# Dense projections in plain F32, one product per tile pair, with weights used in nine landing slots

## The chip, the cores and the metric

The kernel runs on one core of a Trainium2 chip, as one launch. The metric is device time in microseconds, the median of several executions. A profiled execution gives a page and a trace. In both, PE is the matrix engine (TensorE), PEld its weight loads, DVE the VectorE, ACT the ScalarE, POOL the GpSimd engine, and SP the engine that issues nearly all weight DMAs. "L2021" is line 2021 of the kernel.

## The reference

256 tokens and 256 context rows of width 1024, all in float32, go through three blocks:

- Two mixer layers with modulation: `a` is grouped-query attention with axial rotary positions (16 heads, 4 key heads), `b` is a neighbourhood attention with a position bias. Each has an input projection (`a_in` 1024 to 2560, `b_in` 1024 to 4096) and an output projection (`a_out`, `b_out`).
- Two transformer layers on the 256 tokens: `qkv0`, stick-breaking attention `s`, `o0`, a dense SwiGLU of hidden width 2816; then `qkv1`, causal attention `m` with a distance bias, and `o1`.
- A mixture of eight SwiGLU experts of hidden width 3584, two for each token, and a last norm.

Cut to the kind of product that the change touches:

```python
px = hx @ w_in                       # a_in, b_in; hc @ w_in for the context rows
yx = (o * jax.nn.silu(z)) @ w_out    # a_out, b_out
qkv = jnp.einsum('bsd,de->bse', h, w_qkv)
hid = jax.nn.silu(h @ w1) * (h @ w3)
y = hid @ w2
```

## The kernel before

**Units of weight.** All dense weights are cut into units of 1 MB (128 partitions by 2048 elements of F32). A list `units` holds them in order of use; SP walks through that list, waits until the landing slot of a unit is free, and issues one DMA (`load_unit`, L721). There are three landing slots, `raw` (`NRAW` = 3), and six places more for units 3 to 8 alone. The 98 units of the projections are "whole" units; the other 24 are modulation weights, which TensorE multiplies straight from the slot where they land (L2043).

**Split.** A whole unit is not used where it lands. ScalarE copies it into `w_hi` (L844), whose type is `fp32r`, a reduced form of F32; VectorE then writes the rest, `w_lo = raw - w_hi` (L1244), in the same type. There are three slots of each (`NSPLIT` = 3). `lo_ready` counts finished splits: TensorE waits on it before it uses a unit, and SP waits on it before it loads another unit into the `raw` slot. `split(upto)` stands at many places in the streams of ScalarE and VectorE, between evacuations, softmax steps and norms, each time for as many units as are to be ready by then.

The activations are split as well: the normalised rows into `h_hi` and `h_lo` (L904 and L1358, for the late norms L914 and L1318), the gated attention outputs through `gated_half` into `attended(0, ...)` and `attended(1, ...)` (the second at L1428, L1471, L1534), and the hidden rows of the SwiGLU into `hid_hi` and `hid_lo` (L1138, L1730).

**Three products.** `three` makes a product of two split operands out of three matmuls that add up in one PSUM bank:

```python
nc.tensor.matmul(out_, a_hi, b_hi, start=start, stop=False)         # L2021
nc.tensor.matmul(out_, a_hi, b_lo, start=False, stop=False)         # L2022
return nc.tensor.matmul(out_, a_lo, b_hi, start=False, stop=stop)   # L2023
```

The stationary operand is 128 by 128. The moving one has 512 columns (weights move over a tile of tokens, or two sets of 256 rows over the weights) or 256 columns (the 256 tokens over the weights). `half_group` walks through the four chunks of one unit for one PSUM bank; `out_pair` is the same for `b_out`, `o0` and `o1`, where each pair of heads is multiplied as soon as it is gated; `ff_out` and the loop after it are the SwiGLU.

**Order.** The order on each engine is written by hand: start, norm `n0`, `a_in` with modulation units between its blocks, attention `a`, `a_out`, norm `n1`, `b_in`, attention `b` (with the last block of `b_in` and `b_out` in its rounds), norm `n2`, `qkv0`, attention `s` (with the rest of `qkv0` and `o0` in its rounds), norm `n3`, the SwiGLU, norm `n4`, `qkv1`, attention `m` (likewise), the router, and the experts. Attention, the norms' transposes with `diag` (L2073), the spreading of a gate row (L2347), the modulation units and all expert products (L2581, L2588) already are plain F32 matmuls; the trace shows each of these as two records on PE.

**Experts.** SP streams 48 expert units for each visit of an expert through a ring of 16 slots of 1 MB (`load_expert_unit`, L757): three in `ring_t`, four in `ring_h`, three in `raw`, and six in `ring_w`, which lies over `w_hi` and `w_lo`. The first 16 are issued at the end of the dense part: slots 7 to 9 as the last splits are done (`lo_ready`), slots 10 to 15 after the last dense product.

Of the kernel before, what the change touches and what calls it, by code (L numbers as in the profile page):

```python
# [14 lines left out]
P = 128  # L15
D = 1024
CH = D // P
TOK = 256
# [11 lines left out]
NRAW, NSPLIT = 3, 3  # L30
NFIRST = 6
# [68 lines left out]
def build(nc, A, out):  # L100
# [92 lines left out]
    whole_units = [n for n in range(NS) if n not in {unit_at[f"mod{l}", c, half] for l, blocks in MODS for c in blocks for half in range(2)}]  # L193

    def splits_before(n):

        return sum(m < n for m in whole_units)

    def beyond(m, n):

        return whole_units[min(splits_before(m + 1) + n, len(whole_units)) - 1] + 1

# [67 lines left out]
    def units_ready(st, i):  # L270

        name, out = filled[st]
        done = unit_at[name, QKV_ORDER[1], 1] + 1
        for j in range(i + 1):
            for _, pos, half, k in fill(st, j):
                if k == blocks_of[name][pos] - 1:
                    done = step_unit(name, pos, half) + 1
            if (PAIRS // 2 - 1, 1) in pairs_at(j):
                done = unit_at[out, 1, 0] + 1
        return done + 3  # L280

    def units_by(st, j):

        if (PAIRS // 2 - 1, 1) in pairs_at(j, 0):
            return unit_at[filled[st][1], 1, 1] + 1
        return units_ready(st, j - 1)

# [4 lines left out]

    def b_units_by(j):

        return at["b_out"] + 1 + sum(j >= r for r in (4, 8, 13, 16))
# [6 lines left out]
    with top:  # L302
# [35 lines left out]
        with ExitStack() as ring_place:  # L338

            ring_w = sb("ring_w", [P, 2 * NSPLIT, UW], F32, ring_place)  # L340
        w_hi = sb("w_hi", [P, NSPLIT, UW], F32R)
        w_lo = sb("w_lo", [P, NSPLIT, UW], F32R)
# [7 lines left out]
        h_hi = sb("h_hi", [P, CH, 2 * TOK], F32R, ahead)  # L350
        h_lo = sb("h_lo", [P, CH, 2 * TOK], F32R, ahead)
# [25 lines left out]
        with ExitStack() as attended_place:  # L377

            att_b_hi = sb("att_b_hi", [P, PAIRS, TOK], F32R, attended_place)
            att_b_lo = sb("att_b_lo", [P, PAIRS, 2 * TOK], F32R, attended_place)  # L380
# [7 lines left out]
        with ExitStack() as attended_place:  # L388

            att_hi = sb("att_hi", [P, PAIRS, TOK], F32R, attended_place)  # L390
            att_lo = sb("att_lo", [P, PAIRS, TOK], F32R, attended_place)
# [9 lines left out]
        hid_hi = sb("hid_hi", [P, 2, 512], F32R, lay_2)  # L401
        hid_lo = sb("hid_lo", [P, 2, 512], F32R, lay_2)
# [112 lines left out]
        def split_slot(n):  # L515

            return splits_before(n) % NSPLIT

        def unit_view(ring, n, a):
            return ring[:, split_slot(n), :].rearrange("p (a n) -> p a n", a=a)  # L520


# [3 lines left out]
        def raw_place(n):  # L526

            return n if n < NRAW else n - NFIRST

        def raw_unit(n):  # L530

            if NRAW <= n < NRAW + NFIRST:
                k = n - NRAW
                return first_h[:, k, :] if k < 1 else first_q[:, k - 1, :]
            return raw[:, raw_place(n) % NRAW, :]

        def raw_landed(n):
            if NRAW <= n < NRAW + NFIRST:
                return first_landed[n - NRAW], 16
            return landed[raw_place(n) % NRAW], 16 * (raw_place(n) // NRAW + 1)  # L540

        def raw_unit_before(n):

            before = raw_place(n) - NRAW
            return before if before < NRAW else before + NFIRST
# [2087 lines left out]
```

## Time and profile before

| | |
|---|---|
| median of three runs | 1859.58 us (1859.01 to 1862.31) |
| the profiled execution | 1861.32 us |
| its span, first to last instruction | 1859.5 us |
| busy: PE, PEld | 1734.7 us (93%), 1107.8 us (60%) |
| busy: DVE, ACT, POOL | 650.2 us (35%), 531.0 us (29%), 66.1 us (4%) |
| moved by DMA | 501.45 MB |

The span is read in two parts. Up to about 1009 us lies the dense part: projections, attention, norms, router. From there to the end lie the experts. A matmul's record on PE includes its filling and draining, so that records of back-to-back matmuls overlap: the time that a matmul costs is the step from its start to the start of the next one, not its length.

### The profile page before, as it was taken

To read this page: it belongs to the slowest core of one execution; us is meant where nothing else is said; L and a number is where in the kernel's file an instruction comes from. 1 tells how busy PE (TensorE), PEld (TensorE's weight loads), DVE (VectorE), ACT (ScalarE), POOL (GpSimd) and SP (SyncE) were. 2 spreads that over 40 slices of the span, in tenths; PEclk is the share of its full clock that TensorE was granted. 3 is DMA by queue.
4 is the path that set the end of the run, shared out by engine and by line. 5 is a ranking of instruction groups with operands and counts; after the bars stand their busy time and mean duration, and the time that the engine had idled before them with its cause. 6 is when DMAs were issued, how large, how long until landed. Compare 5 with 4: busy or idle time off the path is not lost.

```text
span 1859.5 us, 39347 instructions
## 1 busy us (share of the span) xinstructions
PE 1734.7 (93%) x17299; PEld 1107.8 (60%) x17299; DVE 650.2 (35%) x1122; ACT 531.0 (29%) x920; POOL 66.1 (4%) x64
## 2 busy tenths in 40 slices
PE   6999998999989989999988999999999999988886
PEld 3776667786668779998866454434435354423323
DVE  3664855235776765556664001010000100000001
ACT  3435834334555644334452000001000010000001
POOL 0120000011200000000001000000000000000000
PEclk9999999999999999999999999999999999999999
DMA  8362014754425735556539999999999999999996
GB/s 330 135 227 91 2 69 154 211 172 87 81 76 166 189 114 193 192 182 201 184 111 366 328 419 421 411 425 412 425 413 423 381 401 424 412 426 414 424 423 273
DMA packets 166930, 501.45 MB, mean 270 GB/s; under 512 B 27000, under 2 KB 54048, under 8 KB 150384
## 3 DMA queue, kind: packets, MB, share of 16 engines
q1 hardware_dynamic: 163824, 491.82, 70.6%
q0 software_dynamic: 1888, 6.62, 1.1%
q8 instruction: 136, 2.23, 0.5%
q10 hardware_dynamic: 1056, 0.57, 0.1%
q14 instruction: 26, 0.21, 0.0%
HBM read 496.84 MB, written 2.12 MB: 268 GB/s over the span
## 4 chain that ended last, share of the span: by engine, by line
PE 69%; issue 13%; DVE 6%; ACT 5%; DMA 4%; SPq 2%; POOL 1%; ACTq 0%; POOLq 0%; DVEq 0%
PE bank L2588 21%; PE bank L2021 10%; PE bank L2023 10%; PE bank L2022 10%; PE bank L2581 8%; DMA ring_t<-in_e_w 2%; PE bank L2180 2%; SPq L757 2%; ACT w_hi L844 1%; DVE w_lo L1244 1%; DMA ring_h<-in_e_w 1%; PE bank L2205 1%; PE bank L2219 1%; PE bank L2043 1%; PE bank L2534 1%
## 5 line engine op out<-in xcount | busy, mean ns | idle before, releaser
L1244 DVE TENSOR_TENSOR w_lo<-raw,w_hi 128x2048 fp32r<-128x2048 f32 x98 | 224.2, 2290 | 194.6 <-ACT w_hi L844 194.6
L2021 PE MATMUL bank<-h_hi,w_hi 128*128 128x256 f32 (+1 forms) x864 | 261.4, 303 | 4.4 <-DVE w_lo L1244 3.2
L2022 PE MATMUL bank<-h_lo,w_hi 128*128 128x256 f32 (+1 forms) x864 | 258.2, 299 | 0.0
L2023 PE MATMUL bank<-h_hi,w_lo 128*128 128x256 f32 (+1 forms) x864 | 258.2, 299 | 0.0
L844 ACT ACTIVATE w_hi<-raw 128x2048 fp32r<-128x2048 f32 x98 | 186.9, 1910 | 158.0 <-PE bank L2023 107.4
L2588 PE MATMUL bank<-ring_w,xe 128*32 128x512 f32 (+1 forms) x1920 | 187.6, 540 | 11.1 <-DMA ring_w<-in_e_w 11.1
L2021 PEld LDWEIGHTS bank<-h_hi,w_hi 128*128 128x128 f32 x864 | 165.4, 191 | 13.6 <-DVE w_lo L1244 5.2
L2022 PEld LDWEIGHTS bank<-h_lo,w_hi 128*128 128x128 f32 x864 | 165.5, 192 | 5.5 <-issue 0.2
L2023 PEld LDWEIGHTS bank<-h_hi,w_lo 128*128 128x128 f32 x864 | 165.3, 191 | 5.0
L1873 DVE TENSOR_TENSOR act_f<-act_s,bank 128x512 f32<-128x512 f32 (+1 forms) x40 | 22.7, 617 | 403.5 <-PE bank L2588 403.5
L2588 PEld LDWEIGHTS bank<-ring_w,xe 128*32 128x32 f32 x1920 | 60.9, 110 | 135.6 <-issue 105.2
L2588 PE MATMUL bank<-ring_h,xe 128*32 128x384 f32 (+1 forms) x1280 | 126.7, 541 | 5.3 <-DMA ring_h<-in_e_w 5.3
L1186 ACT ACTIVATE act_t<-bank 128x512 f32<-128x512 f32 (+1 forms) x40 | 19.2, 544 | 360.1 <-PE bank L2534 360.1
L2021 PE MATMUL bank<-w_hi,h_hi 128*128 128x512 f32 x288 | 115.2, 400 | 0.4 <-DVE h_lo L1358 0.4
L2023 PE MATMUL bank<-w_hi,h_lo 128*128 128x512 f32 x288 | 112.3, 390 | 0.0
L2022 PE MATMUL bank<-w_lo,h_hi 128*128 128x512 f32 x288 | 112.2, 390 | 0.0
L2588 PE MATMUL bank<-ring_t,xe 128*32 128x512 f32 (+1 forms) x960 | 96.0, 541 | 6.6 <-DMA ring_t<-in_e_w 5.9
L2588 PE MATMUL bank<-raw,xe 128*32 128x512 f32 (+1 forms) x960 | 94.9, 540 | 6.6 <-DMA raw<-in_e_w 6.6
L2588 PEld LDWEIGHTS bank<-ring_h,xe 128*32 128x32 f32 x1280 | 39.7, 110 | 81.9 <-issue 67.5
L2581 PE MATMUL bank<-ring_w,act_t 128*32 128x256 f32 x1440 | 80.8, 380 | 5.4 <-DMA ring_w<-in_e_w 5.4
L1179 ACT ACTIVATE act_s<-bank 128x512 f32<-128x512 f32 (+1 forms) x40 | 19.2, 543 | 223.9 <-PE bank L2588 223.9
L2581 PE MATMUL bank<-ring_h,act_t 128*32 128x256 f32 x1280 | 73.2, 381 | 1.6 <-DMA ring_h<-in_e_w 1.6
(344 smaller groups left out, 2165.2 us busy)
## 6 DMA issues: line engine op xcount, KB each, us to landing
ring_w<-in_e_w SPq DMA_DIRECT2D x72, 1024.0 KB, 16.3
ring_h<-in_e_w SPq DMA_DIRECT2D x64, 1024.0 KB, 17.5
ring_t<-in_e_w SPq DMA_DIRECT2D x48, 1024.0 KB, 17.2
raw<-in_e_w SPq DMA_DIRECT2D x40, 1024.0 KB, 17.7
ring_w<-in_e_w SPq DMA_DIRECT2D x48, 768.0 KB, 13.2
raw<-in_w SPq DMA_DIRECT2D x33, 1024.0 KB, 5.1
raw<-in_w_qkv SPq DMA_DIRECT2D x24, 1024.0 KB, 5.1
ring_h<-in_e_w SPq DMA_DIRECT2D x32, 768.0 KB, 16.7
```

The source lines that it names most:

```text
L757: sp.dma_start(dst, src).then_inc(x_landed[n % RING], 16)
L844: nc.scalar.activation(w_hi[:, split_slot(m), :], raw_unit(m), ACT.Copy).then_inc(hi_ready, 1)
L1179: ins = nc.scalar.activation(act_s[:, t, 0:width], bank[t][:, 0:width], ACT.Silu)
L1186: ins = nc.scalar.activation(hidden_place(p, t), bank[3 + t][:, 0:width], ACT.Copy)
L1244: nc.vector.tensor_tensor(w_lo[:, split_slot(m), :], raw_unit(m), w_hi[:, split_slot(m), :].bitcast(F32), ALU.subtract).then_inc(lo_ready, 1)
L1873: ins = nc.vector.tensor_tensor(act_f[:, t, 0:width], act_s[:, t, 0:width], bank[3 + t][:, 0:width], ALU.mult)
L2021: nc.tensor.matmul(out_, a_hi, b_hi, start=start, stop=False)
L2022: nc.tensor.matmul(out_, a_hi, b_lo, start=False, stop=False)
L2023: return nc.tensor.matmul(out_, a_lo, b_hi, start=False, stop=stop)
L2180: return nc.tensor.matmul(bank[b][part, c0:c0 + nk], query_operand(st, h, q0)[:, part], key_operand(st, h, k0, nk), start=start, stop=stop)
L2581: ins = nc.tensor.matmul(result_bank(t, last)[b * TILE:(b + 1) * TILE, :], turned_hidden(p, local, t), w[:, i * D + b * TOK:i * D + (b + 1 ...
L2588: ins = nc.tensor.matmul(bank[t if kind == 1 else 3 + t][g * TILE:(g + 1) * TILE, 0:width], xe[:, c, t * TILE:(t + 1) * TILE], w[:, g * wi ...
```

## The change

Both operands of a dense projection stay F32, and each product of three matmuls becomes one matmul. The splits go, of weights, norms, gated outputs and hidden rows, with their tiles and semaphores. Weights are used where they land: the freed space makes nine landing slots (`NRAW` = 9), and SP waits for the last matmul that used a slot (`wait_used`) instead of for its split. The normalised rows are written once, even chunks by VectorE and odd ones by ScalarE. Gated outputs go straight into the place of the queries (`q_b`, `q_2`; in `a` into `h`). Nine of the 16 ring slots of the experts are now the landing slots, each loaded as its last dense unit is used.

```diff
-NRAW, NSPLIT = 3, 3
-NFIRST = 6
+NRAW = 9
+FIRST_AT, NFIRST = 3, 6
...
-        h_hi = sb("h_hi", [P, CH, 2 * TOK], F32R, ahead)
-        h_lo = sb("h_lo", [P, CH, 2 * TOK], F32R, ahead)
+        h = sb("h", [P, CH, 2 * TOK], F32, ahead)
...
-            if s < 10:
-                return raw[:, raw_place(NS - 10 + s) % NRAW, :]
-            return ring_w[:, s - 10, :]
+            return raw[:, raw_place(NS - RING + s) % NRAW, :]
...
                 if n >= NRAW + NFIRST:
-
-                    m = raw_unit_before(n)
-                    if m in whole_units:
-                        sp.wait_ge(lo_ready, splits_before(m + 1))
-                    else:
-                        wait_used(sp, m)
+                    wait_used(sp, raw_unit_before(n))
...
-            for m in range(7, 10):
-                sp.wait_ge(lo_ready, splits_before(NS - 9 + m))
-                load_expert_unit(m, 0)
-            sp.wait_ge(product, len(group_engine))
-            for m in range(10, RING):
+            for m in range(7, RING):
+                wait_used(sp, NS - RING + m)
                 load_expert_unit(m, 0)
...
-                    act.wait_ge(*raw_landed(m))
-                    if splits_before(m) >= NSPLIT:
-                        wait_used(act, whole_units[splits_before(m) - NSPLIT])
-                    nc.scalar.activation(w_hi[:, split_slot(m), :], raw_unit(m), ACT.Copy).then_inc(hi_ready, 1)
...
-                    dve.wait_ge(hi_ready, splits_before(m + 1))
-                    nc.vector.tensor_tensor(w_lo[:, split_slot(m), :], raw_unit(m),
-                                            w_hi[:, split_slot(m), :].bitcast(F32), ALU.subtract).then_inc(lo_ready, 1)
...
-                for c in range(CH):
+                for c in range(1, CH, 2):
                     act.wait_ge(*reached(st, "transposed", c + 1))
-                    nc.scalar.activation(h_hi[:, c, 0:TOK], late_turned(c), ACT.Copy, scale=late_gain(st, c)).then_inc(stage_sem["h_hi"], 1)
+                    nc.scalar.activation(h[:, c, 0:TOK], late_turned(c), ACT.Copy, scale=late_gain(st, c)).then_inc(stage_sem["h_odd"], 1)
...
-                        gate(p, mixed_home(p), gated_half(p)).then_inc(stage_sem["gated"], 1)
+                        gate(p, mixed_home(p), attended(st, p)).then_inc(stage_sem["gated"], 1)
...
                 if i == 0:
-                    pe.wait_ge(lo_ready, splits_before(m + 1))
+                    pe.wait_ge(*raw_landed(m))
...
-                        ins = three(b[:], h_hi[:, k, cols], h_lo[:, k, cols], hi[:, c, :], lo[:, c, :], first_, last_)
+                        ins = nc.tensor.matmul(b[:], h[:, k, cols], w[:, c, :], start=first, stop=last)
...
-                        ins = three(b[:, 0:form[2]], hi[:, c, cols], lo[:, c, cols], h_hi[:, k, 0:form[2]], h_lo[:, k, 0:form[2]],
-                                    first_, last_)
+                        ins = nc.tensor.matmul(b[:, 0:form[2]], w[:, c, cols], h[:, k, 0:form[2]], start=first, stop=last)
```

`out_pair`, `ff_out` and the SwiGLU loop change in the same way, and every `split(...)` call in the streams of ScalarE and VectorE is taken out.

## Rows read from the trace of the kernel before

**Rows 1.** The page, first part: busy time, share, instructions.

```profile
PE 1734.7 (93%) x17299; PEld 1107.8 (60%) x17299; DVE 650.2 (35%) x1122; ACT 531.0 (29%) x920; POOL 66.1 (4%) x64
```

**Rows 2.** Busy time by stage: stretch, its length, each engine, clock, DMA, GB/s.

```profile
20.00:160.00 140.00, 136.07 (x714) 104.34 (x707) 77.89 (x139) 52.84 (x70) 19.42 (x15) 1.00 0.59 209
160.00:248.00 88.00, 80.43 (x1111) 51.64 (x1110) 68.63 (x172) 71.45 (x196) 0.00 (x0) 1.00 0.02 8
248.00:432.00 184.00, 176.98 (x1007) 148.49 (x1005) 65.42 (x64) 60.40 (x71) 12.54 (x9) 0.98 0.53 163
432.00:672.00 240.00, 217.39 (x1843) 166.21 (x1843) 162.96 (x275) 134.62 (x241) 17.19 (x12) 0.99 0.46 117
672.00:862.00 190.00, 188.88 (x1332) 176.38 (x1331) 111.39 (x93) 82.47 (x69) 0.69 (x1) 1.00 0.55 178
862.00:1009.00 147.00, 133.22 (x1098) 113.63 (x1097) 89.47 (x202) 66.72 (x135) 7.93 (x15) 0.95 0.58 213
1009.00:1859.00 850.00, 796.35 (x10184) 346.13 (x10184) 70.66 (x157) 58.03 (x132) 8.11 (x8) 1.00 0.99 402
```

**Rows 3.** Groups of PE instructions, shapes apart: first matmul of each three.

```profile
L2021 PE MATMUL bank<-h_hi,w_hi 128*128 128x256 f32 x736 | 211.3, 287 | 4.4 <-DVE w_lo L1244 3.2 <-DVE q L1342 1.2
L2021 PE MATMUL bank<-w_hi,h_hi 128*128 128x512 f32 x288 | 115.2, 400 | 0.4 <-DVE h_lo L1358 0.4
L2021 PE MATMUL bank<-h_hi,w_hi 128*128 128x512 f32 x128 | 50.1, 392 | 0.0
L2021 PE MATMUL bank<-w_hi,hid_hi 128*128 128x512 f32 x88 | 34.9, 396 | 0.0
L2021 PE MATMUL bank<-w_hi,att_hi 128*128 128x512 f32 x64 | 27.5, 429 | 0.0
L2021 PE MATMUL bank<-w_hi,att_b_hi 128*128 128x512 f32 x32 | 13.6, 426 | 1.5 <-DVE w_lo L1244 0.8 <-DVE att_b_lo L1471 0.7
```

**Rows 4.** Timeline of PE in `a_out` and the SwiGLU: start, length, instruction.

```profile
289.93 0.39 PE L2021 MATMUL bank<-w_hi,h_hi 128*128 128x512 f32 x1
...
290.61 0.39 PE L2021 MATMUL bank<-w_hi,h_hi 128*128 128x512 f32 x1
...
719.81 0.39 PE L2021 MATMUL bank<-w_hi,hid_hi 128*128 128x512 f32 x1
...
722.61 0.28 PE L2021 MATMUL bank<-h_hi,w_hi 128*128 128x256 f32 x1
...
726.91 0.28 PE L2021 MATMUL bank<-h_hi,w_hi 128*128 128x256 f32 x1
```

**Rows 5.** Timeline of PE: plain F32 matmuls, two records each.

```profile
385.45 0.59 PE L2347 MATMUL bank<-gate_row,gate_sel 128*128 128x512 f32 x1
...
386.74 0.59 PE L2347 MATMUL bank<-gate_row,gate_sel 128*128 128x512 f32 x1
...
1103.72 6.66 PE L2581 MATMUL bank<-raw,act_t 128*32 128x256 f32 x120
```

**Rows 6.** What PE waited for, 20 to 1009 us: total, times, longest.

```profile
PE bank L2295 <- ACT prob_t L1032: 7.8, 4, 4.2
PE bank L2073 <- DVE diag L1312: 5.5, 2, 5.0
...
PE bank L2021 <- DVE w_lo L1244: 4.0, 4, 1.7
...
PE bank L2073 <- DVE h_lo L1358: 3.0, 5, 1.3
PE bank L2090 <- DVE h_lo L1318: 3.0, 3, 2.0
```

**Rows 7.** The chain that ended last, 20 to 1009 us, by line.

```profile
by line: PE bank L2021 19.0%; PE bank L2023 18.4%; PE bank L2022 18.4%; issue 6.3%; PE bank L2180 4.0%; ACT w_hi L844 2.5%; DVE w_lo L1244 2.4%; PE bank L2205 1.9%; PE bank L2219 1.8%; PE bank L2043 1.6%; PE bank L2310 1.2%; PE bank L2236 1
```

**Rows 8.** What SP's queue waited for, whole span.

```profile
SPq L721 <- DVE w_lo L1244: 749.0, 91, 94.8
```

**Rows 9.** Timeline of SP: the last loads of the experts' first 16.

```profile
993.32 3.27 SPq L757 DMA_DIRECT2D ring_w<-in_e_w  x6
```

More of the change, by code:

```diff
@@ L605, in build @@
                    "diag": {st: norm_tiles[st] for st in whole}}
[L606 to L608 removed]
+        signals["transposed"] = {st: CH for st in whole}
+        for role in ("h_even", "h_odd"):
+            signals[role] = {st: CH // 2 for st in whole}
         for role in ("root_spread", "root_kept"):
@@ L1226, in _ @@
         def _(dve):
-            state = {"split": 0}
             last_count = {}
@@ L1642, in _ @@
                     ins.then_inc(sem("a_qk_done"), 1)
-                    split(min(state["split"] + 1, beyond(unit_at["a_in", cb, 1], 3) if tt >= TT else ahead_to))
             def gate_a(p, b, o):
@@ L1654, in _ @@
             residual("a_out", "a", 4, lambda t: t // TT)
-            norm("n1", 4, lambda c, w: gain[:, 1, c, w:w + 1], lambda c, w: mod[:, 1, c, w:w + 1], last_unit["a_out"], None,
-                 lambda: split(beyond(last_unit["a_out"], 2)))
-            for pos in range(7):
-                split(beyond(step_unit("b_in", pos, 1), 2))
-                if pos == 4:
-                    add_gates(4, 6)
+            norm("n1", 4, lambda c, w: gain[:, 1, c, w:w + 1], lambda c, w: mod[:, 1, c, w:w + 1], last_unit["a_out"])
+            add_gates(4, 6)
             def gate_bx(p, b, o):
@@ L2143, in linear @@
                         for i, f in enumerate(forms(cb)):
-                            half_group(name, cb, half, i, f, reached(st, "h_lo", CH) if st and cb == 0 and half else None)
+                            half_group(name, cb, half, i, f, st if cb == 0 and i == 0 else None)
                             if between:
@@ L2165, in out_pair @@
                 if p % 4 == 0:
-                    pe.wait_ge(lo_ready, splits_before(m + 1))
-                pe.wait_ge(*reached(st, "out_lo", p + 1))
-                hi, lo = unit_view(w_hi, m, 4), unit_view(w_lo, m, 4)
+                    pe.wait_ge(*raw_landed(m))
+                pe.wait_ge(*reached(st, "gated", p + 1))
+                w = unit_view(m, 4)
                 for t in range(TT):
-                    tok = slice(t * P, (t + 1) * P)
-                    ins = three(bank[(g0 + cb * TT + t) % 4][:], attended(0, st, p)[:, tok], attended(1, st, p)[:, tok], hi[:, p % 4, :], lo[:, p % 4, :],
-                                p == 0, p == PAIRS - 1)
+                    ins = nc.tensor.matmul(bank[(g0 + cb * TT + t) % 4][:], attended(st, p)[:, t * P:(t + 1) * P], w[:, p % 4, :],
+                                           start=p == 0, stop=p == PAIRS - 1)
                     if p == PAIRS - 1:
@@ L2356, in _ @@
             for i in range(4):
-                half_group("a_in", 0, 0, i, ("rows", i), None, "n0" if i == 0 else None)
+                half_group("a_in", 0, 0, i, ("rows", i), "n0" if i == 0 else None)
                 if i == 0:
@@ L2364, in _ @@
             for i in range(4):
-                half_group("a_in", 0, 1, i, ("rows", i), None, "n0" if i == 0 else None)
+                half_group("a_in", 0, 1, i, ("rows", i), "n0" if i == 0 else None)
             def turn_a(cb):
@@ L2432, in ff_out @@
                             n = slice(half * 512, (half + 1) * 512)
-                            ins = three(bank[4 + 2 * t + half][:], hid_hi[:, j % 2, tok], hid_lo[:, j % 2, tok], hi[:, c, n], lo[:, c, n],
-                                        j == 0 and c == 0, j == HF - 1 and c == 1)
+                            ins = nc.tensor.matmul(bank[4 + 2 * t + half][:], hid_f[:, j % 2, tok], w[:, c, n],
+                                                   start=j == 0 and c == 0, stop=j == HF - 1 and c == 1)
                         if j == HF - 1 and (t, half) != (1, 1):
```

311 lines of the change are left out of this document (63 added, 248 removed).

## The prediction, as made before the changed kernel was run

> **What bounds the kernel now.** I began with the page's busy times: PE is busy in 93% of the span, DVE in 35% and ACT in 29% [rows 1]. An average over stages decides nothing, so the next view was the busy time by stage [rows 2]. The reader is to see three kinds of stage. From 20 to 160 us (`a_in`), 248 to 432 us (`a_out` and most of `b_in`) and 672 to 862 us (the SwiGLU) PE idles 3.9, 7.0 and 1.1 us: its own work sets the pace. In the attention stages (160 to 248, 432 to 672, and 862 to 1009 with the router) it idles 7.6, 22.6 and 13.8 us. That is 56.0 us of idle time in 989 us. From 1009 us on, the experts keep the DMA engines at a share of 0.99 and 402 GB/s, for 850 us.
>
> Then the chain of waits from 20 to 1009 us [rows 7]: 55.8% of it is the three matmuls of the projections, 2.5% the ScalarE copy `w_hi` and 2.4% the VectorE subtraction `w_lo`, together 4.9% of 989 us, 48.5 us. So the splits are on the chain in places, but what mostly stands there is the matmuls. The list of what PE waited for agrees in size: 4.0 us on `w_lo`, 3.0 us and 3.0 us on the two forms of `h_lo` [rows 6]. SP waited 749.0 us on `w_lo` before it loaded a unit [rows 8], which looks large; but only a load that lands late costs anything, and a PE that idles 56.0 us has not been waiting for weights.
>
> **The price of a product before.** A record's length does not count here, the step from start to start does. The counts are 736 products with 256 moving columns and 288 + 128 + 88 + 64 + 32 = 600 with 512 [rows 3]. In `a_out` one product of three matmuls takes 290.61 - 289.93 = 0.68 us; in the SwiGLU four take 722.61 - 719.81 = 2.80 us, 0.70 us each, and twelve with 256 columns take 726.91 - 722.61 = 4.30 us, 0.358 us each [rows 4]. I put 0.68 us on the 416 products whose operands are normalised rows or those of `a_out`, and 0.70 us on the other 184: 282.9 + 128.8 = 411.7 us. The 736 narrow ones take 263.5 us. Sum: 675.2 us of PE.
>
> **The price of a plain product.** The trace has plain F32 matmuls, and each stands as two records. With a 128 by 128 stationary tile and 512 columns the only case is the spreading of a gate row: from the first to the fourth of its records are 386.74 - 385.45 = 1.29 us, 0.43 us a record, 0.86 us a product [rows 5]. For 256 columns and a full stationary tile there is no row. The nearest has 256 columns, with four narrow tiles side by side: 120 records in 6.66 us are 30 steps; without the 0.38 us that the last record needs to drain it is 6.28 us over 29 steps, 0.217 us a step and 0.433 us for the two of one product [rows 5]. From below, half of the 512 column price is 0.43 us; from above, four single matmuls at a third of 0.358 us make 0.48 us [rows 4]. I take 0.433 us, since it is a step of the very kind and width.
>
> So the 600 wide products go from 411.7 to 600 x 0.86 = 516.0 us, the 736 narrow ones from 263.5 to 736 x 0.433 = 318.7 us. PE gets 834.7 - 675.2 = **159.5 us more** to do. Three matmuls become one instruction, but that one costs 1.2 to 1.26 times the three. The weight loads don't change this: on PEld they overlap the matmuls before and after.
>
> The Trainium skill has a rule for this, in "FP8 and Floating Point Precision", section "TensorE Precision Notes": a true F32 product takes four passes through the array (high and low parts, each with each), where three reduced ones would leave out the product of the two low parts. Taken as four thirds of the 675.2 us, an estimate from that page gives 225 us more, not 159.5. The rows agree on the direction and on a smaller amount: two records at 0.43 us stand against four steps of 0.227 us, 0.91 us.
>
> **What is removed.** On PE's path: the waits on the low parts, 4.0 + 3.0 + 3.0 = 10.0 us [rows 6], all gone, because a norm's chunk, a weight unit and a gated output now need one step in place of three. Off PE: every unit's copy and subtraction, on engines that were busy in 78 of 140 us or less in the projection stages and 163 of 240 us in the busiest attention stage [rows 2]. In the attention stages a split delays the softmax steps queued behind it on ScalarE and VectorE, and PE waits for those, as with the 7.8 us on `prob_t` [rows 6]. Of the 56.0 us of idle time, 10.0 are the low parts, and 5.5 us wait for the norm's `diag`, behind statistics that the change does not touch [rows 6]; that leaves 40.5 us. The least that goes is nothing, as PE's own steps could simply be that far apart from softmax latency; the most is all. I take half, 20 us: the 48.5 us of splits on the chain [rows 7] say that much of it hangs on them, and the wait that then ends last is the softmax chain itself (scores, maximum, exponent, turn), which stays. Gain: **30 us**. Its upper bound is 10.0 + 48.5 = 58.5 us, if the whole of the splits on the chain comes back.
>
> **What is moved.** Loads: with nine slots SP runs further ahead. It waits in the order of its list, and behind it stand the bias loads, then the experts; those waits are the same as before, and each unit is loaded no later than before, since the ninth unit back is free long before the third unit back is split. Cost nothing; its cover is the projections that run meanwhile, at DMA shares of 0.46 to 0.59 [rows 2]. If that cover were gone, the longest wait of this kind would be one 1 MB load, 5 us at 213 GB/s [rows 2], and it would stand ahead of one unit.
>
> The experts' first 16 loads: nine go as their dense units are used, where six went after the last dense product, at 993.32 us [rows 9]. At the 402 GB/s of that stage [rows 2] six units take 16 us, so they landed about when the experts began, at 1009 us. Landing earlier frees nothing, as the ring has 16 slots before and after and the next load waits for PE's use of the first unit. I cost it at nothing; the bound on the gain is those 16 us. The experts' 850 us move as a block.
>
> **Sum.** The profiled execution took 1861.3 us, 1.8 us more than its span of 1859.5 us and 1.7 us above the median of the runs shown. 1861.3 + 159.5 - 30 = 1990.8 us; less 1.7 us for the median, **1989 us**. That is 7.0% slower.
>
> **Rivals.**
>
> *More comes back.* PE's records overlap, so that a wait shorter than a record's drain is not idle time in any view, and the splits were on the chain more than PE's idle time tells. For it: the 48.5 us [rows 7]. Against it: the projection stages, which hold most of the products, idle 12.0 of 514 us [rows 2]. With the full 58.5 us: 1960 us.
>
> *A narrow product costs four single steps.* Nothing in the trace shows 256 columns against a full stationary tile in plain F32; each pass might keep the step of a single matmul, 0.12 us. Then the narrow products cost 0.48 us: 736 x 0.047 = 35 us more, 2024 us. Against it: at 512 columns the same reckoning would give 0.91 us and the rows show 0.86 us [rows 4, 5]. With 0.91 us at 512 columns too it is 600 x 0.05 = 30 us more again, 2054 us. That last case is what the rule of the Trainium skill, "FP8 and Floating Point Precision", section "TensorE Precision Notes", makes of this kernel if each of the four passes goes at the pace of a single matmul.
>
> *Faster: a plain record has a lower price in a long run.* The row of 0.43 us comes from two products between others. If plain records in a row, with the next weights loaded meanwhile, took the step of a single matmul (0.227 and 0.12 us), the products would cost 600 x 0.454 + 736 x 0.24 = 449 us in place of 675.2 us, and with the 30 us the time would be about 1604 us. The change wins from the point where the two kinds of record fall under some 0.36 and 0.18 us. Against it: the experts' 29 steps in a row at 0.217 us [rows 5].
>
> *No change.* The products stay off the path because weights arrive late anyway: SP's 749.0 us [rows 8]. It would need PE idle time of some 160 us, and there is 56.0 us [rows 2]. This gives 1860 us and has next to no chance.
>
> **How the numbers follow.** A measurement of this kernel tells about 0.2% from no change. Forecast (1968 to 2015 us, from all of the idle time but the 5.5 us gone to little gained): 0.78. More comes back (1945 to 1968 us): 0.08. Four steps (2015 to 2060 us): 0.09. Faster: 0.03. No change: 0.02. Slower holds the first three, 0.95. The range leaves out the far half of each neighbour, the faster case and no change: 1955 to 2024 us.
>
> **What would show it.** In the changed profile: two records for a projection's product, 0.43 us apart at 512 columns and near 0.217 us at 256; PE's busy time up by some 140 us in the dense part, and experts that begin near 1009 + 130 = 1139 us and last 850 us; stages `a_in` and SwiGLU longer by 160 x 0.18 = 29 us and 11 x (8 x 0.16 + 32 x 0.075) = 40 us; no wait of PE on a landed weight; PE idle in the attention stages down to about half. Wrong would be a record step far from 0.43 or 0.217 us, waits of PE on `raw`, or attention stages that get shorter by more than their products grow.

## The result

The changed kernel takes **1979.1 us** (median of four runs, 1978.8 to 1980.5) against 1860.9 us for the kernel before on the same chip. The ratio is 1.0635, with a 95% interval of 1.0617 to 1.0654: 6.4% slower. The prediction was 1989 us with a range of 1955 to 2024 us.

The profiled execution took 1978.9 us with a span of 1976.8 us. The experts begin at 1128.1 us in place of 1009.0 us and last 848.7 us in place of 850.5 us. So the whole difference arises in the dense part, which got 119.1 us longer. It has two terms: at the steps read below the products cost 157.7 us more, and 38.6 us come back elsewhere.

### The profile page after: what moved, and what is told of

Same layout as the page of the kernel before. It is cut to its first block, busy times and chain, and to the rows that moved or that the text cites. A ratio compares the mean times of both kernels' runs of the same rounds, so it can differ in the third digit from the quotient of the medians.

```text
span 1976.8 us, 36118 instructions
## 1 busy us (share of the span) xinstructions
PE 1880.8 (95%) x15963; PEld 1008.2 (51%) x15963; DVE 392.5 (20%) x944; ACT 317.8 (16%) x742; POOL 60.1 (3%) x64
## 4 chain that ended last, share of the span: by engine, by line
PE 67%; issue 9%; DMA 3%; SPq 2%; DVE 1%; ACT 1%; POOL 0%; POOLq 0%; ACTq 0%; DVEq 0%
PE bank L2351 19%; PE bank L1897 11%; PE bank L2215 8%; PE bank L2344 7%; PE bank L1895 6%; PE bank L1934 4%; PE bank L2196 4%; DMA ring_t<-in_e_w 2%; SPq L701 2%; PE bank L1943 2%; DMA ring_h<-in_e_w 1%; PE bank L1999 1%; PE bank L2027 1%; PE bank L2297 1%; PE bank L2073 1%
## 5 line engine op out<-in xcount | busy, mean ns | idle before, releaser
L2351 PE MATMUL bank<-raw,xe 128*32 128x384 f32 (+1 forms) x2880 | 280.3, 540 | 17.3 <-DMA raw<-in_e_w 17.2
L1897 PE MATMUL bank<-h,raw 128*128 128x256 f32 (+1 forms) x1024 | 281.1, 433 | 0.0
L1895 PE MATMUL bank<-raw,h 128*128 128x512 f32 x544 | 238.4, 594 | 0.0
L1897 PEld LDWEIGHTS bank<-h,raw 128*128 128x128 f32 x1024 | 192.4, 190 | 81.6 <-issue 63.1
L2351 PEld LDWEIGHTS bank<-raw,xe 128*32 128x32 f32 x2880 | 91.7, 110 | 203.7 <-issue 162.7
L1895 PEld LDWEIGHTS bank<-raw,h 128*128 128x128 f32 x544 | 101.6, 190 | 123.7 <-issue 123.6
L2215 PE MATMUL bank<-h,raw 128*128 128x256 f32 x704 | 153.8, 379 | 0.0
L2215 PEld LDWEIGHTS bank<-h,raw 128*128 128x128 f32 x704 | 133.6, 190 | 21.9 <-issue 4.3
L2344 PE MATMUL bank<-raw,act_t 128*32 128x256 f32 x2240 | 125.6, 380 | 7.4 <-DMA raw<-in_e_w 7.2
L2344 PEld LDWEIGHTS bank<-raw,act_t 128*32 128x32 f32 x2240 | 71.5, 110 | 57.8 <-DMA raw<-in_e_w 10.4
L2351 PEld LDWEIGHTS bank<-ring_h,xe 128*32 128x32 f32 x1280 | 39.6, 110 | 80.7 <-issue 67.2
L2196 PE MATMUL bank<-raw,hid_f 128*128 128x512 f32 x176 | 77.2, 592 | 0.0
```

Of the source, the lines that this page charges most:

```text
L1895: ins = nc.tensor.matmul(b[:], h[:, k, cols], w[:, c, :], start=first, stop=last)
L1897: ins = nc.tensor.matmul(b[:, 0:form[2]], w[:, c, cols], h[:, k, 0:form[2]], start=first, stop=last)
L2196: ins = nc.tensor.matmul(bank[4 + 2 * t + half][:], hid_f[:, j % 2, tok], w[:, c, n], start=j == 0 and c == 0, stop=j == HF - 1 and c == 1)
L2215: ins = nc.tensor.matmul(bank[g % 4][:, i * TOK:(i + 1) * TOK], w[:, c, f], h[:, c, 0:TOK], start=c == 0, stop=c == CH - 1)
L2344: ins = nc.tensor.matmul(result_bank(t, last)[b * TILE:(b + 1) * TILE, :], turned_hidden(p, local, t), w[:, i * D + b * TOK:i * D + (b + 1 ...
L2351: ins = nc.tensor.matmul(bank[t if kind == 1 else 3 + t][g * TILE:(g + 1) * TILE, 0:width], xe[:, c, t * TILE:(t + 1) * TILE], w[:, g * wi ...
```

## The profile after

The page's busy times, against [rows 1]: PE has 146 us more to do with 1336 instructions fewer, while DVE and ACT lose 258 and 213 us of work, little of which had stood in PE's way (35.6 us by experiment 2).

```profile
PE 1880.8 (95%) x15963; PEld 1008.2 (51%) x15963; DVE 392.5 (20%) x944; ACT 317.8 (16%) x742; POOL 60.1 (3%) x64
```

The busy time by stage, with the boundaries at the same events as in [rows 2] (stretch, its length, busy time of PE, PEld, DVE, ACT and POOL, clock, DMA share, GB/s):

```profile
20.00:185.50 165.50, 164.07 (x565) 76.50 (x558) 46.76 (x123) 26.14 (x52) 19.41 (x15) 1.00 0.51 185
185.50:272.00 86.50, 80.45 (x1103) 50.32 (x1103) 62.91 (x156) 64.55 (x179) 0.00 (x0) 1.00 0.11 38
272.00:490.60 218.60, 213.59 (x719) 121.30 (x717) 19.34 (x38) 23.84 (x46) 9.68 (x9) 0.98 0.40 123
490.60:742.00 251.40, 243.06 (x1588) 142.14 (x1588) 110.03 (x234) 91.07 (x199) 14.10 (x12) 1.00 0.46 120
742.00:969.50 227.50, 227.11 (x894) 168.03 (x894) 27.68 (x44) 12.21 (x20) 0.70 (x1) 1.00 0.48 155
969.50:1128.00 158.50, 151.52 (x901) 102.86 (x899) 51.74 (x174) 38.32 (x109) 7.93 (x15) 0.97 0.47 177
```

The lengths are to be compared stage by stage: 140 became 165.5 us in `a_in` (+25.5), 88 became 86.5 in attention `a` (-1.5; it has hardly any projection in it), 184 became 218.6 (+34.6), 240 became 251.4 (+11.4), the SwiGLU's 190 became 227.5 (+37.5), and 147 became 158.5 (+11.5). PE's idle time, length less busy, went from 56.0 to 28.2 us, and most of that in the two stretches with attentions `b`, `s` and `m`: from 22.6 to 8.3 us and from 13.8 to 7.0 us.

The groups of PE by shape, against [rows 3]; these are the three largest rows of the projections. Each product has two records, so that 768 and 704 records are the 736 narrow products; the 544 are 272 of the 600 wide ones, whose other rows have the same length:

```profile
L1895 PE MATMUL bank<-raw,h 128*128 128x512 f32 x544 | 238.4, 594 | 0.0
L1897 PE MATMUL bank<-h,raw 128*128 128x256 f32 x768 | 170.5, 380 | 0.0
L2215 PE MATMUL bank<-h,raw 128*128 128x256 f32 x704 | 153.8, 379 | 0.0
```

The chain, 820 to 885 us, in the SwiGLU. It is nothing but matmuls, one after the other, so that its pieces divided by their counts are the steps for which [rows 5] had to stand in:

```profile
by line: PE bank L2215 66.1%; PE bank L2196 34.3%
...
821.49 13.81 PE bank L2215 x64
835.30 6.87 PE bank L2196 x16
842.17 13.81 PE bank L2215 x64
855.98 6.87 PE bank L2196 x16
```

A record with 256 columns takes 13.81 / 64 = 0.2158 us, one with 512 columns 6.87 / 16 = 0.4294 us. All products: 1200 x 0.4294 + 1472 x 0.2158 = 832.9 us, where 834.7 us were predicted.

What PE waited for from 20 to 1128 us, against [rows 6]. No row has a landed weight (before, 1.1 us in two waits), and what is left are statistics, norm chunks and the softmax:

```profile
PE bank L1842 <- DVE diag L1172: 5.7, 2, 5.0
PE bank L1858 <- DVE h L1180: 2.4, 2, 2.0
PE bank L1943 <- DVE k L1200: 2.2, 4, 0.6
PE bank L2249 <- DVE facts L1574: 1.9, 1, 1.9
PE bank L1968 <- ACT prob_t L877: 1.9, 5, 0.9
```

SP's timeline at the end of the dense part, against [rows 9]: nine of the experts' first units are issued from 1090.59 us on. The experts begin at 1128.1 us, 7.7 us after the router's gather (`pick`) starts; before it was 6.3 us, with less of that stretch at half clock (a granted clock of 0.69 against 0.56). In the first 30 us of the experts PE waits for no weight in either kernel, so that landing earlier was worth nothing, as predicted.

```profile
1088.53 2.01 SPq L701 DMA_DIRECT2D ring_h<-in_e_w  x4
1090.59 20.79 SPq L701 DMA_DIRECT2D raw<-in_e_w  x9
```

## Experiments

In the words of the diffs below, the changed kernel is "after". A stage's time is taken from one profiled execution each, from its first score matmul to the first matmul of what follows; that of `m` runs to the router's gather and so has the router's norm and logits in it, 9.3 us before and 9.4 us in "after". "Half clock" is a granted clock of 0.50, 1.2 in place of 2.4 GHz.

**1. Splits kept, product plain** (`e1_splits_kept`). The kernel before with one edit; the low parts are still made and waited for, but left out of the result:

```diff
-                nc.tensor.matmul(out_, a_hi, b_hi, start=start, stop=False)
-                nc.tensor.matmul(out_, a_hi, b_lo, start=False, stop=False)
-                return nc.tensor.matmul(out_, a_lo, b_hi, start=False, stop=stop)
+                return nc.tensor.matmul(out_, a_hi.bitcast(F32), b_hi.bitcast(F32), start=start, stop=stop)
```

> The kernel before with all its splits, copies and waits, in which each product of three matmuls is one plain F32 matmul of the two high parts (the low parts are left out of the result, though still made). Theory (two terms that add: products cost PE 158 us more, splits gone give 39 us back): products alone, so 1861 + 158 = 2019 us less whatever longer products cover; 1995 to 2020 us, and PE idle of 40 to 56 us ahead of the experts. Rival (the 39 us come from the nine landing slots and from loads, not from the splits): also near 2018 us, but with PE idle where it waits on landed weights. Rival (longer products cover the splits by themselves, so that taking splits away gave nothing): 1979 us, as the changed kernel.

Measured: 1998.6 us, ratio 1.0730 (1.0710 to 1.0749); the experts begin at 1147.1 us. So with plain products the splits, and whatever else the change does, cost 1998.6 - 1979.1 = 19.5 us (18 us by the two ratios, 19.0 us by the start of the experts). The products alone raise the start of the experts by 138.1 us, not by the 157.7 us that PE does more. The waits show why: they are the same as in [rows 6], but shorter, on `prob_t` 5.0 in place of 7.8 us and on `w_lo` 1.0 in place of 4.0 us. None is for a landed weight, which answers the rival of the loads. The windows give 1127.10 - 1087.54 = 39.6 us of idle PE, where it was 56.0 us:

```profile
PE bank L2293 <- ACT prob_t L1032: 5.0, 4, 2.8
...
PE bank L2071 <- DVE h_lo L1358: 2.8, 4, 1.3
PE bank L2088 <- DVE h_lo L1318: 2.6, 2, 2.0
...
PE bank L2021 <- DVE w_lo L1244: 1.0, 2, 0.5
```

```profile
20.00:1147.10 1127.10, 1087.54 (x5764) 662.98 (x5755) 576.40 (x943) 470.14 (x781) 56.83 (x52) 0.99 0.43 136
```

**2. Three matmuls, nothing split** (`e2_three_unsplit`). "After", with each product as three matmuls in the reduced type; activations are written in that type by their own step, and fixed tiles (`fixed`, and `future` in `out_pair`) stand for all weights, which are loaded but left out:

```diff
+            def reduced(out_, a, b, start, stop):
+                nc.tensor.matmul(out_, a, b, start=start, stop=False)
+                nc.tensor.matmul(out_, a, b, start=False, stop=False)
+                return nc.tensor.matmul(out_, a, b, start=False, stop=stop)
...
-                        ins = nc.tensor.matmul(b[:, 0:form[2]], w[:, c, cols], h[:, k, 0:form[2]], start=first, stop=last)
+                        ins = reduced(b[:, 0:form[2]], fixed[:, 0:P], h[:, k, 0:form[2]].bitcast(F32R), first, last)
```

> The changed kernel with three reduced matmuls for each product as before, but with no splits at all: weights are replaced by a fixed tile of the reduced type (they land as usual and are left out of the result), activations are rounded once. Routing follows other numbers, so that the experts may take another number of visits: what counts is the time up to the first expert product, 1009 us before and 1128 us in the changed kernel. Theory (two terms that add): 1128 - 158 = 970 us. Rival (splits were hidden, the change's give-back comes from longer products covering softmax waits): near 1009 us. Rival (the landing slots are too late for faster products): over 1000 us, with PE waiting on landed weights.

Measured: the experts begin at 973.4 us, 35.6 us before those of the kernel before, 154.7 us before those of "after". (Its total, 2146 us, says nothing: other numbers route tokens to more visits of experts.) This is the other half of the same account: with three matmuls the splits cost 35.6 us, with plain products 19. PE idles 953.40 - 924.67 = 28.7 us in this kernel, as long as in "after", and waits for no landed weight:

```profile
20.00:973.40 953.40, 924.67 (x7104) 758.45 (x7097) 318.84 (x763) 255.70 (x603) 52.37 (x52) 0.99 0.50 161
```

So some 28 us of idle time belong to norms and softmax at either price of a product, and the splits added 27 us to it with three matmuls, 11 us with plain products.

**3. A single matmul in the reduced type** (`e4_one_reduced`). The same with `return nc.tensor.matmul(out_, a, b, start=start, stop=stop)` alone; two thirds of each product are left out as well.

> As the run with three reduced matmuls for each product and no splits, but with a single one (weights replaced by the fixed tile, all low parts left out). Theory (PE sets the pace of the dense part): the products fall from 675 to 225 us, so the time up to the first expert product falls from about 970 us by up to 450 us; the part of it that does not come back shows what bounds next, in the attention stages softmax on DVE and ACT, in the projections the loads at 5 us a unit. Expected 560 to 680 us. Rival (something else than PE sets the pace of the projections): over 800 us.

Measured in a single execution: the experts begin at 636.4 us, within the range expected. Taking 450 us (two thirds of 675.2) off PE brings the start of the experts forward by 337 us only; PE idles 616.4 - 504.0 = 112.4 us there, 19.5 us of it in waits for landed weights, and the trace has 78.5 us of half clock up to the experts, where experiment 2 has 13.7 us. So PE sets the pace at the prices of both kernels here and over a good part of the way down to this one; but attention `a`, with hardly any projection in it, takes 79.6 us in this run as in experiment 2.

**4. Fewer landing slots** (`e3_six_slots`, `e7_seven_slots`, `e8_eight_slots`). "After" with a smaller ring in the dense part; the other slots idle until the experts load:

```diff
-            return raw[:, raw_place(n) % NRAW, :]
+            return raw[:, raw_place(n) % DENSE, :]
```

> The changed kernel with six landing slots for the dense part in place of nine (six is the number of units that the kernel before could hold ahead of PE, three landed and three split). Theory: loads are no term of the sum; 1979 us within 0.2%. Rival (nine slots gave part of the 39 us): 1985 to 2000 us with PE waiting on landed weights.

> The changed kernel with seven landing slots in the dense part (the other two idle until the experts load). With nine the time is 1979 us, with six 2004.6 us: 16.9 us of waits on modulation units that had not landed, up to the first attention, and clock dips after them. Theory: the slots hold units that are landing, waiting, or in use until their last product, and the list needs a certain number ahead of a modulation unit; with seven the first stage is still late, by about two thirds of the 25 us: 1990 to 1998 us. Rival: six was just below a threshold and one slot more covers the landing of a unit altogether: 1979 to 1983 us.

> The changed kernel with eight landing slots in the dense part. Theory: a last part of the waits on modulation units stays, 1983 to 1988 us. Rival: eight are enough and nine bring nothing: 1979 us within 0.2%.

Measured: 2004.6 us (1.0759, 1.0738 to 1.0780) with six, 1980.9 us (1.0637, 1.0620 to 1.0654) with seven, 1978.9 us (1.0627, 1.0610 to 1.0644) with eight. My theory was wrong all three times: six slots are not enough (and cost more than the rival's 1985 to 2000 us), and seven already are, so that neither the seventh nor the eighth leaves a part of the waits. In the six-slot kernel PE waits for modulation units, 16.9 us in four waits, and the first of these places can be read off two timelines. First PE (with the clock by windows below it), then SP:

```profile
PE bank L1814 <- DMA raw<-in_w_mod: 16.9, 4, 4.4
```

```profile
95.35 1.04 PE L1814 MATMUL bank<-raw,silu_c 128*4 128x512 f32 x8
100.51 1.16 PE L1814 MATMUL bank<-raw,silu_c 128*4 128x512 f32 x8 [4.12 <-DMA raw<-in_w_mod]
```

```profile
93.00:100.00 7.00, 3.39 (x14) 0.87 (x12) 0.00 (x0) 0.60 (x1) 0.00 (x0) 1.00 0.49 157
100.00:105.00 5.00, 4.49 (x25) 3.52 (x26) 2.16 (x6) 2.33 (x4) 0.00 (x0) 0.66 1.05 407
```

```profile
81.72 14.10 SPq L667 DMA_DIRECT2D raw<-in_w_mod  x2
95.86 1.05 SPq L667 DMA_DIRECT2D raw<-in_a_w_in  x2
```

Between two blocks of `a_in` PE multiplies a pair of modulation units in 2 us. The second load of that pair hangs on the slot of an `a_in` unit that is in use until PE is done with it, just before the pair; it is issued some 14 us after the first (the row of SP covers both) and lands after PE has come to it. The 4.1 us of idle time are followed by a stretch at half clock. In "after", with nine slots, the two loads of a pair go out within 5.0 or 0.9 us:

```profile
42.53 5.00 SPq L665 DMA_DIRECT2D raw<-in_w_mod  x2
...
94.18 0.92 SPq L665 DMA_DIRECT2D raw<-in_w_mod  x2
```

The experts begin 23.6 us later than in "after". The waits are 16.9 us of it. Up to the experts the clock in the traces stands at half for 30.7 us against 17.1 us; if PE works all through the 13.6 us more, half of them is lost, 6.8 us (an estimate), and the two make up the 23.6 us.

**5. Where the splits cost** (`e9_outputs_unsplit`, `e10_weights_high_only`, `e11_all_off`), and **can a complete kernel be spared them** (`e5_copy_on_gpsimd`, `e6_subtract_on_gpsimd`, `e12_every_other_on_gpsimd`). All six start from the kernel before. The last three keep all low parts and move work of 24 weight units (those of the rounds of attentions `s` and `m`; in the last one every other of them) to GpSimd. This is the edit for the copies; for the subtractions GpSimd waits for `hi_ready` and writes `w_lo`:

```diff
+            for m in pool_units["s"]:
+                pool.wait_ge(*raw_landed(m))
+                wait_used(pool, whole_units[splits_before(m) - NSPLIT])
+                nc.gpsimd.tensor_copy(w_hi[:, split_slot(m), :], raw_unit(m)).then_inc(hi_pool, 1)
```

> The kernel before, with one change: the copies to w_hi of the 24 units that are used in the rounds of attention s and of attention m (the last eight of qkv0 and the four of o0, and the same of qkv1 and o1) go from ScalarE to GpSimd, which is idle there. Measured so far: without any split the kernel with three matmuls passes attention s in 94.1 us in place of 101.4 us, and attention m in 100.6 us in place of 109.7 us, 16.4 us together. Theory: these are split steps that stand between softmax steps on ScalarE and VectorE, half of them ScalarE's copies (24 at 1.92 us, 46 us of ScalarE); attention s and m each get 3 to 4 us shorter, and the time is about 1854 us, below both kernels. Rival 1: the 16 us hang on the low parts of the gated outputs or on VectorE's subtractions, and not on the copies: 1861 us within 0.2%. Rival 2: GpSimd takes 5 us or more for a copy of 128 by 2048 (it takes 1.6 us for 128 by 512 where it adds the position bias) or slows VectorE, so that units are split late: PE waits on w_lo, 1865 us or more.

> The same for the other half of the split: for these 24 units the subtraction to w_lo goes from VectorE (24 at 2.28 us, 55 us) to GpSimd; ScalarE keeps the copies. Theory: attention s and m get 4 to 5 us shorter each, about 1852 us, below both kernels. Rival 1: 1861 us within 0.2%, if VectorE's share is not what PE waited for. Rival 2: GpSimd needs 4 x 1.6 = 6.3 us or more for a unit, and PE uses up a unit of o0 in 8 x 0.68 = 5.4 us, so that PE waits on w_lo in the rounds with o0 and o1, 4 units each: 1865 to 1885 us.

Measured: 1863.2 us with the copies moved (1.0001, 0.9992 to 1.0010), 1876.4 us with the subtractions moved (1.0079, 1.0065 to 1.0093). The first is where rival 1 put it, but not for its reason: the table below has `m` 4.7 us shorter and `s` 5.2 us longer, and the two cancel. The second is where rival 2 put it, with 8.0 us of PE's waits on GpSimd's `w_lo`. The next three were made on this; the expectation of the first takes the cancelled sum for "nothing".

```diff
-                        gate(p, bank[O_BANK[st][0]][:, 0:TOK], gated_half(p)).then_inc(stage_sem["gated"], 1)
+                        gate(p, bank[O_BANK[st][0]][:, 0:TOK], attended(0, st, p)).then_inc(stage_sem["gated"], 1)
...
-                    if m not in whole_units:
+                    if m not in whole_units or m in of_pool:
...
-                    pe.wait_ge(lo_ready, splits_before(m + 1))
+                    pe.wait_ge(*split_done((lo_ready, None), m))
```

> The kernel before, in which the gated outputs of attentions b, s and m (8 pairs of heads each) are written once, by the gate itself, in the reduced type: ScalarE's copy and VectorE's subtraction of each pair are gone, PE waits for the gate alone, and the third matmul of b_out, o0 and o1 takes the weight's low part a second time. So the low parts of these outputs are left out; the number of matmuls is the same. Moving ScalarE's copies of 24 weight units to GpSimd brought nothing (1.0001, interval 0.9992 to 1.001), so the 24 us that the splits cost in these three attention stages (7.3, 7.3 and 9.1 us, from the kernel without splits) hang on something else. Theory: the gated outputs' three steps in a row, through two engines and back; this run then gets back half of it or more, 10 to 20 us: 1842 to 1852 us. Rival: they hang on VectorE's subtractions of the weights, which stand in the same queue as the maxima and the scaling of the softmax: under 4 us here, 1858 to 1862 us.

> The kernel before without VectorE's subtraction to w_lo for the 24 units of the rounds of attention s and m (55 us of VectorE): ScalarE still copies, PE and SP wait for the copy, and the matmul that took the weight's low part takes the activation's low part a second time. So the low parts of these units are left out. Theory of the outputs: under 4 us come back, 1858 to 1862 us. Rival, the subtractions: most of the 16.4 us of attention s and m, 1846 to 1853 us.

> All three together: outputs of b, s and m unsplit, no w_lo for the 24 units, their copies on GpSimd; low parts are left out as in the two runs before. In attention s and m no split step stands on ScalarE or VectorE any more, in b only those of weights. If the 24 us are made of these steps, attention s and m pass in about 94 and 101 us, and with b the time is 1838 to 1845 us. If single removals bring little and this brings all of it, the steps cover for one another, and the wait that ends last is the other one each time; if this too stays near 1855 us or above, the 24 us come from somewhere else, for example from the half clock stretches.

Measured: 1855.9 us (0.9969, 0.9959 to 0.9979), 1849.9 us (0.9939, 0.9926 to 0.9953), 1843.4 us (0.9903, 0.9888 to 0.9918). All are under 1% from the kernel before, though clear of its noise. Times of the three attention stages in us:

| kernel | b | s | m |
|---|---|---|---|
| before | 106.5 | 101.4 | 109.7 |
| three matmuls, nothing split | 99.2 | 94.1 | 100.6 |
| outputs of b, s, m unsplit | 103.3 | 98.2 | 109.0 |
| no subtraction for the 24 units | 106.5 | 98.2 | 102.3 |
| both, and the 24 copies on GpSimd | 103.5 | 95.4 | 101.0 |
| copies on GpSimd | 106.3 | 106.6 | 105.0 |
| subtractions on GpSimd | 106.7 | 115.7 | 109.8 |
| every other subtraction on GpSimd | 106.8 | 110.8 | 114.9 |
| "after" | 108.6 | 109.8 | 116.3 |

Of the 16.4 us that splits cost in `s` and `m`, VectorE's subtractions of weights make 3.2 + 7.4 = 10.6 us and the outputs 3.2 + 0.7 = 3.9 us; with the copies off ScalarE too it is 6.0 + 8.7 = 14.7 us, so these copies add next to nothing once the other two are gone, at least as they are here, on GpSimd. The theory of the outputs expected 10 to 20 us and saw 6.4 us (3.2 of them in `b`), its rival under 4 us: neither range was met, and the subtractions were the larger part in `s` and `m`. The parts add up, they do not cover for one another.

What the subtractions cost is seen in what PE waits for from attention `s` to the experts, first in the kernel before, then without them. The waits on the weight itself make 2.9 us of the difference; those on the evacuation `k`, which stands in VectorE's queue, and on the softmax's `prob_t` make 6.0 us:

```profile
PE bank L2295 <- ACT prob_t L1032: 7.8, 4, 4.2
PE bank L2180 <- DVE k L1339: 4.5, 4, 1.4
PE bank L2021 <- DVE w_lo L1244: 3.2, 3, 1.7
```

```profile
PE bank L2314 <- ACT prob_t L1041: 4.1, 4, 1.3
PE bank L2199 <- DVE k L1348: 2.2, 4, 0.6
...
PE bank L2037 <- DVE w_lo L1253: 0.3, 1, 0.3
```

**6. Every other subtraction on GpSimd** (`e12_every_other_on_gpsimd`), the last try at a complete kernel below both:

> The kernel before, complete, with VectorE's subtraction moved to GpSimd for every other one of the 24 units (12 units, 27 us of VectorE). With all 24 moved the kernel got slower, as GpSimd took 4.65 us for a subtraction and PE waited for it; with the subtractions left out attention s and m got 10.6 us shorter. Theory: a unit in two leaves GpSimd twice the time for each, PE no longer waits on it, and half of the 10.6 us comes back: 1855 to 1859 us, faster than before by 0.2 to 0.4%, with every low part kept. Rival: what counts is the latency of the single subtraction (4.65 in place of 2.29 us) where a unit is split just in time; then PE still waits at some of the 12, and the time is 1861 to 1868 us.

Measured: 1873.2 us, ratio 1.0055 (1.0041 to 1.0069). Both ranges were missed. The rival had the sign, but the latency of the subtraction is not all of it. The groups of POOL and VectorE show the subtraction on GpSimd at 4.6 us (half of the 12, those of `s`), and `att_lo` at 1176 ns where the kernel before (last line) has 422 ns for the same 16 instructions. The timeline of POOL, VectorE and PE then shows one such place, and the windows the clock:

```profile
L1981 POOL TENSOR_TENSOR w_lo<-raw,w_hi 128x2048 fp32r<-128x2048 f32 x6 | 28.1, 4682 | 87.9 <-ACT w_hi L855 87.9
...
L1545 DVE TENSOR_TENSOR att_lo<-work,att_hi 128x256 fp32r<-128x256 f32 x16 | 18.8, 1176 | 9.7 <-ACT att_hi L1035 9.7
...
L1534 DVE TENSOR_TENSOR att_lo<-work,att_hi 128x256 fp32r<-128x256 f32 x16 | 6.7, 422 | 9.7 <-ACT att_hi L1024 9.7
```

```profile
606.60 4.63 POOL L1981 TENSOR_TENSOR w_lo<-raw,w_hi 128x2048 fp32r<-128x2048 f32 x1 [11.72 <-ACT w_hi L855]
...
607.70 3.82 DVE L1545 TENSOR_TENSOR att_lo<-work,att_hi 128x256 fp32r<-128x256 f32 x1
611.44 0.74 DVE L1353 SCALAR_TENSOR_TENSOR q<-bank,diag 128x256 f32<-128x256 f32 x2
...
611.90 0.58 PE L2040 MATMUL bank<-h_hi,w_hi 128*128 128x256 f32 x1 [2.52 <-DVE q L1353]
```

```profile
604.00:611.30 7.30, 5.38 (x46) 5.14 (x44) 7.27 (x9) 4.21 (x8) 4.63 (x1) 1.00 1.00 195
611.30:618.10 6.80, 6.20 (x58) 4.94 (x58) 0.88 (x3) 1.26 (x4) 0.00 (x0) 0.50 0.99 169
```

VectorE's small subtraction ends at 611.52 us, 0.3 us after GpSimd's (606.60 + 4.63 = 611.23 us); the evacuation `q` behind it is late, PE waits 2.52 us for it, and the next 6.8 us pass at half clock. So nothing complete was found that is faster than the kernel before; the three faster kernels all leave low parts out.

## Why the prediction was right, step by step

**PE sets the pace: held.** 119.1 us of longer dense part out of 157.7 us of longer PE work, and no new wait. Experiment 2 says it most directly: between three matmuls and a plain product, with no split on either side, lie 154.7 us.

**The price of a plain product: held.** 0.4294 and 0.2158 us a record against 0.43 and 0.217 us from the gate row and the experts [rows 5]; the products grew by 157.7 us, where 159.5 us were predicted. The step from four narrow stationary tiles to a full one, the least certain of the sum, changed nothing. The stages show it in their own way: `a_in` +25.5 us (29 predicted) and the SwiGLU +37.5 us (40 predicted). The rule of the Trainium skill in "FP8 and Floating Point Precision", section "TensorE Precision Notes", gave the direction; counted at the pace of a single reduced matmul, its four passes would have made 225 us (an estimate), and the trace shows 157.7 us.

**The rivals of price: out.** Both that a narrow product costs four single steps and that records get cheaper in a long run are answered by the chain of the SwiGLU, where 64 records in a row keep one step, 0.2158 us, above the 0.18 us at which the change would have won.

**The gain: right in kind, too small, and partly by luck as near as it was.** 30 us were predicted and 38.6 us came, and the make-up was different. I had counted the 10.0 us of waits on low parts and half of the 40.5 us of other idle time, all as splits that are gone. Of the 10.0 us not all went: PE still waits 2.4 us for the late norms' chunks, which need a step as well. Half of the 40.5 us was a guess between nothing and all. Experiment 1 divides the gain otherwise: taking the splits away is worth 19.0 us (1147.1 - 1128.1), and 19.6 us (157.7 - 138.1) come back with all splits still there, because longer products in the same rounds give the splits more time: PE idles 39.6 us there in place of 56.0 us. Without splits, longer products cover next to nothing: 28.7 us of idle time in experiment 2 and 28.2 us in "after". The term that was missing from the sum is this cover.

That idle time fell to about half (56.0 to 28.2 us) is what the prediction said, but 38.6 us of gain are more than the 27.8 us of idle time that went. The rest is found by adding up the steps of all projection matmuls in the two traces, from start to start. At the median step of their kind they make 676.9 us before and 832.8 us after, so that the price was 155.9 us more, 1.8 us under the account above. What their steps took beyond that, counted idle time apart, is 16.6 us before and 7.7 us after (2.5 us of the 8.9 us at half clock); inside a group of products and at full clock, 78 steps were over 0.02 us too long before, 7.9 us in all, and 29 after, 3.0 us. So the first rival's reason, waits too short to show as idle time, holds for some 5 us of the gain, and the sum had put it at nothing; what ends such a short wait no view shows.

**The attention stages.** They got longer, as predicted, and by less than their products grew: the rounds of `s` hold 64 products with 512 columns and 64 with 256, 64 x (0.859 - 0.69) + 64 x (0.432 - 0.358) = 15.6 us more, those of `m` as many, and the stages took 8.4 and 6.6 us more. What the splits cost in them before was above all VectorE's subtractions of the weights, 2.29 us each, and by the waits of experiment 5 more through the steps queued behind them than through the later moment at which a weight is ready: the waits on `w_lo` that go with them are 2.9 us, well under the 10.6 us.

**Loads cost nothing: true of this kernel, for a narrower reason than I gave.** PE never waited for a landed weight. But "each unit is loaded no later than before" and "one 1 MB load, 5 us, ahead of one unit" undervalued what hangs on it: with six slots a unit that is used where it lands blocks its slot until its last product, and PE's four waits of 4.1 to 4.4 us with their clock make 23.6 of the 25.5 us that this costs. From seven slots on it is nothing that stands out of the noise.

**Experts as a block: held.** 848.7 us after 850.5 us.

## What to carry to other kernels

Price a product by the step of its records, and look for a row of the same type and width, even a tiny one: four records of a gate row and 120 of the experts gave the main term to 1 or 2%. A gain on other engines is worth only what PE waits for, and longer work in its place covers part of those waits by itself; running the new product with the old side work, and the old product without it, separates the two. A buffer that is used where it lands is held until its last use, so its count has a threshold, here between six and seven, that no average of DMA shows.

## What was not expected of the hardware

- **VectorE and GpSimd stop each other.** A VectorE subtraction with both operands in SBUF took 3.82 us in place of 0.42 us and ended 0.3 us after GpSimd's subtraction, while VectorE's operations that read PSUM kept their time beside GpSimd's (`stick` from `bank`, 0.54 us in either case). With copies on GpSimd, VectorE's subtractions in attention `s` went from 2.29 to 2.74 us and its scans of 256 columns from 0.67 to 0.87 us. The Trainium skill, "SBUF — State Buffer", section "SBUF: two separate sides", has this as an exclusive lock on a pair of ports that the two share, held for a whole instruction, also where VectorE has two inputs in SBUF; the trace agrees, with the numbers above. That is probably also how the run with copies on GpSimd is to be read, though no run separates it: 4.7 us gained in `m`, 5.2 us lost in `s`, where the scans are.
- **A short idle stretch of PE can cost more than itself.** At waits of 2.5 to 4.4 us the granted clock fell to 0.50 for 3.4 to 6.8 us, in the runs with six slots and with every other subtraction on GpSimd. Not each such wait did that: one of 2.84 us in experiment 1 and one of 2.54 us with all subtractions on GpSimd left the clock at 1.00.
- **A GpSimd subtraction of 128 by 2048 took 4.65 us**, where four times the 1.6 us of its bias additions led me to expect 6.3 us; a copy took 1.90 us at the median and up to 4.71 us.
